# A two-layer conv / gating decoder trunk: the gating mixer's bf16 weight copies move from the first up-projection to the first down-projection, the other copies are cut in halves

## The diff under test

The 24 copies of mixer B's weights are taken out of up-projection 0 and put into down-projection 0, one in each unit from the fifth on, after the unit before it has finished on TensorE. The copies of the down weights, in both layers, are issued as two halves of 2,816 columns, each behind a weight group and type of its own, so that there are 32 in a layer in place of 16; a load of down weights waits for both halves.

```diff
 def up_pool(k, e, l):
-    casts = [(k.wdn_d[l * NCH + c], k.f_dn_d[l * NCH + c], ("wdn16", l, c)) for c in range(NCH)]
-    if l == 0:
-        casts += [(k.wb_d[8 * i + q], d[q], ("wb16", 8 * i + q)) for i, d in enumerate((k.b_v_d, k.b_u_d, k.b_o_d)) for q in range(8)]
+    casts = [(k.wdn_d[l * NCH + c][:, o:o + 2816], k.f_dn_d[l * NCH + c][:, o:o + 2816], ("wdn16", l, c, o)) for c in range(NCH) for o in (0, 2816)]

 def down_weights(k, e, l, n):
-    e.wait_ge(*k.at("wdn16", l, n % NCH))
+    e.wait_ge(*k.at("wdn16", l, n % NCH, 0))
+    e.wait_ge(*k.at("wdn16", l, n % NCH, 2816))

 def down_pool(k, e, l):
+    casts = [(k.wb_d[8 * i + q], d[q], ("wb16", 8 * i + q)) for i, d in enumerate((k.b_v_d, k.b_u_d, k.b_o_d)) for q in range(8)]
     for n in range(down_count(k, l)):
         T, c, p, w0, nw, s, wd = down_unit(k, l, n)
+        if l == 0 and n >= 4 and casts:
+            e.wait_ge(*k.at("dn", l, n - 1, 1))
+            dst, src, event = casts.pop(0)
+            cast(k, e, dst, src, *event)
         if c == 15 and T:
```

## The computation

```python
# D = 2048, D_FF = 5632, batch 2, 8192 positions, float32 inputs
for i in range(2):
    h = rmsnorm(x, norm_i)
    if i == 0:                      # short conv
        b, c, xs = split(h @ a_in, 3)
        x = x + (b * causal_dwconv3(c * xs, a_conv)) @ a_out
    else:                           # spatial gating in chunks of 128
        u, v = split(gelu(h @ b_in), 2)
        gate = tril(b_ws) @ rmsnorm(v) + b_bs
        x = x + (u * gate) @ b_out
    h = rmsnorm(x, f_norm[i])
    g, a = split(causal_dwconv3(h @ f_up[i], f_conv_w[i]) + f_conv_b[i], 2)
    x = x + (silu(g) * a) @ f_down[i]
return rmsnorm(x, final_norm)
```

## Baseline

| | |
|---|---|
| time, median of 3 | 5429.65 us (5301.43 to 6090.26) |
| the profiled execution's time | 5273.01 us |
| its span, slowest core | 5271.5 us |
| spans of the 8 cores | 5234.6 to 5271.5 us |
| TensorE (PE) busy | 5021.6 us, 95% |
| VectorE / GpSimd / ScalarE busy | 2740.8 / 2183.5 / 1775.2 us |
| up-projection 0, about | 1020 to 2090 us |
| down-projection 0, about | 2100 to 2735 us |
| mixer B, about | 2735 to 3470 us |
| GpSimd's DMA queue, whole span | 202.76 MB, 27.5% of the 16 DMA engines' time |

### Its profile

How to read it: one execution, slowest core, us unless ns; L and a number is a source line. 1 busy time by engine, 2 the same in 40 slices (tenths; PEclk the granted TensorE clock), 3 DMA queues, 4 the chain that set the end, 5 groups by cost and what they waited for, 6 DMA issues and landing times.

```text
span 5271.5 us, 95934 instructions; the slowest of 8 cores (5234.6 to 5271.5 us)
## 1 busy us (share of the span) xinstructions
PE 5021.6 (95%) x34586; PEld 3377.3 (64%) x34586; DVE 2740.8 (52%) x3741; ACT 1775.2 (34%) x3362; POOL 2183.5 (41%) x1981
## 2 busy tenths in 40 slices
PE   6999999799999999999999999979999999999998
PEld 3666666566666666666667677746666666666655
DVE  4655636777777777010124243577777777701112
ACT  2233321355555555000013223135555555500000
POOL 0055533667677777111100201156767767611111
PEclk9999999999999999999999999989999999999999
DMA  6256467698977766746553646559883322475898
GB/s 173 40 85 101 73 196 245 163 118 121 115 109 105 109 107 125 251 165 225 199 182 125 216 159 208 174 149 119 122 112 65 67 63 65 118 252 197 273 289 275
DMA packets 197811, 798.04 MB, mean 151 GB/s; under 512 B 20448, under 2 KB 73952, under 8 KB 149984
## 3 DMA queue, kind: packets, MB, share of 16 engines
q0 software_dynamic: 20704, 202.76, 27.5%
q1 hardware_dynamic: 134304, 303.86, 18.7%
q10 hardware_dynamic: 42336, 285.28, 16.4%
HBM read 854.19 MB, written 218.65 MB: 204 GB/s over the span
## 4 chain that ended last, share of the span: by engine, by line
PE 71%; DMA 9%; DVE 8%; POOL 5%; issue 4%; ACT 2%; DVEq 0%; SPq 0%; POOLq 0%; ACTq 0%; another core or an unknown queue 0%
PE ps L109 49%; PE ps L1377 21%; POOL X L1198 3%; DMA xb<-xs 3%; DVE Tg L1153 2%; DMA wA<-f_up 2%; DMA xw<-xa 1%; DVE h L912 1%; ACT s L1081 1%; POOL s L1198 1%; DMA mq<-mo 1%; DVE wA L974 1%; DMA xs<-xb 1%; DVE ps L1146 1%; DMA wo<-wo 1%
## 5 line engine op out<-in xcount | busy, mean ns | idle before, releaser
L109 PE MATMUL ps<-h,wA 128*128 128x344 bf16 x17808 | 2645.3, 311 | 107.7 <-ACT s L1081 66.4
L109 PEld LDWEIGHTS ps<-h,wA 128*128 128x128 bf16 x17808 | 1740.0, 98 | 1012.3 <-issue 156.6
L1377 PE MATMUL ps<-mB,wD 128*128 128x342 bf16 x8448 | 1239.4, 310 | 26.1 <-DMA wD<-wdn 16.7
L1377 PEld LDWEIGHTS ps<-mB,wD 128*128 128x128 bf16 x8448 | 829.2, 98 | 435.3 <-issue 31.1
L160 POOL TENSOR_TENSOR acc<-acc,sq 128x684 f32<-128x684 f32 (+4 forms) x182 | 283.1, 1556 | 1638.8 <-ACT sq L149 1638.8
L974 DVE TENSOR_TENSOR wA<-wA 128x1024 bf16<-128x1024 bf16 x530 | 575.6, 1117 | 74.7 <-DMA wA<-f_up 50.3
L1198 POOL TENSOR_TENSOR X<-X,c 128x344 f32<-128x344 f32 x528 | 558.3, 1057 | 85.3 <-ACT c L1081 12.2
L149 ACT ACTIVATE sq<-xb 128x684 f32<-128x684 f32 (+4 forms) x180 | 134.9, 749 | 1354.5 <-DVE xb L1432 861.1
L1432 DVE TENSOR_TENSOR xb<-xb,ps 128x684 f32<-128x684 f32 x80 | 69.2, 865 | 877.8 <-PE ps L1377 696.3
L1153 DVE SCALAR_TENSOR_TENSOR Ta<-ps,cst,Ta 128x684 f32<-128x684 f32 x528 | 478.6, 927 | 54.2 <-ACT Ta L1093 19.2
L1153 DVE SCALAR_TENSOR_TENSOR Tg<-ps,cst,Tg 128x684 f32<-128x684 f32 x528 | 478.3, 926 | 36.6 <-ACT Tg L1093 4.2
(11 more groups left out here) (101 smaller groups left out, 3477.6 us busy)
## 6 DMA issues: line engine op xcount, KB each, us to landing
wD<-wdn ACTq DMA_DIRECT2D x112, 1408.0 KB, 9.2
wA<-f_up POOLq DMA_DIRECT2D x84, 1024.0 KB, 10.7
wb<-wb ACTq DMA_DIRECT2D x72, 1024.0 KB, 5.2
mq<-mo SPq DMA_DIRECT2D x132, 342.0 KB, 8.2
wdn<-f_dn POOLq DMA_DIRECT2D x32, 1408.0 KB, 25.3
mB<-mq SPq DMA_DIRECT2D x24, 1197.0 KB, 14.7
xb<-xs SPq DMA_DIRECT2D x64, 342.0 KB, 8.9
xl<-xs SPq DMA_DIRECT2D x56, 343.0 KB, 6.0
```

The lines of the kernel that those rows point to most:

```text
L109: ins = e.do.matmul(out, l, r, start=(start and i == 0), stop=(i == len(pairs) - 1), skip_group_check=not start)
L1377: ins = e.do.matmul(k.bank(b, 0, NN), w[:, j * 128:(j + 1) * 128], down_row(k, p, j, c0, c0 + NN), start=(i == 0), stop=(i == NFC - 1))
```

## Forecast, written ahead of the run

TensorE was taken to bound the kernel on both sides; 15 us of stalls less 3 us gained made about 12 us slower. From the middle of 5273 and 5301 us it forecast 5300 us, range 5255 to 5440.

## On the chip

The edit cost 1.4% of the run time.

The change made the kernel slower, by less than 2%: the ratio of its time to the time before is 1.0138, with a 95% interval of 1.0091 to 1.0185, about 73 us. The median of its four runs is 5604.15 us (5357.53 to 5824.5) and that of four runs before 5365.54 us (5300.15 to 6090.26); both medians hold executions in which one die ran at a lower granted clock, which the ratio and the times given of the experiments leave out, and of the traces only that of the kernel with each moved copy as two DMAs is of such an execution (5587.03 us), with the lower clock outside down-projection 0: in that stage it is 0.93 on all eight cores, as after the change. The profiled execution took 5357.53 us, against 5273.01 us before: the two traces are 84.5 us apart.

What follows compares the result with a forecast made beforehand.

Steps and rivals of the forecast that it cites:

- the upper end: Whole kernel: 5440 us, top of the range 5255 to 5440 us, set for the spread of the times.
- Where the copies act: First up- and down-projection: TensorE bounds both, busy 950.67 of 970 and 620.18 of 630 us; copies touch only microseconds between.
- The sum of transfers: Down-projection 0, 24 units: 205 us of transfers already there plus 210 us of moved copies, 415 us in 315 us.
- The excess of 100 us: Down-projection 0: 415 us of transfers do not fit in the 315 us of 24 units.
- the copies would trail into the later units: Down-projection 0: transfers that do not fit in the 24 units make the copies run on into later units.
- about 26 us of lateness: Down-projection 0: what three PSUM pairs and three weight buffers were expected to hide.
- two short stalls at the bulk loads of hidden rows: Down-projection 0: stalls expected at the bulk loads, together 15 us, the whole cost counted.
- everything else lands later: Down-projection 0: other loads land later beside the copies; VectorE already waits 107.5 us in seven places for residual tiles.
- the strongest way to slower: Down-projection 0: full excess of 415 over 315 us stalls TensorE, clock dips on restart, about 5415 us; over 2% slower 0.07.
- The gain: First up-projection: halved copies let weight loads pass sooner, returning 3 us of TensorE's 4.0 us wait on weight sums.
- a wait that the forecast had put down as none of the copies' doing: First up-projection: TensorE's 22.8 us of waits on ScalarE's copies of partial sums, said to be hardly a wait for transfers.
- The forecast had read from the second up-projection: Second up-projection: with fewer copies, its own 16, TensorE idles more, 32.7 against 19.3 us in the first.

## Review

### Why the prediction was wrong

The main cause of the measured outcome: in the 24 units in which they are made, the moved copies and the stage's own transfers together ask the DMA engines for more time than a unit lasts, and the excess came out of TensorE's time almost in full. A copy took 8.0 us of all engines and a unit's own transfers 8.4 us; 16.4 us at the 0.95 that the engines reached is 17.3 us, and a unit went from 12.75 to 16.9 us. Down-projection 0 went from 621.8 to 732.9 us on the median core; with the same copies spread over every second unit it took 644.8 us.

The forecast was about 12 us slower, and about 73 us were measured. That the time still lay in its range of 5255 to 5440 us, and within 2% of before, is no merit of its sum: the upper end was put there for the spread of the times.

Point by point:

- Where the copies act, and that the up-projection would give little back: right in kind. TensorE was the bound on both sides, and taking 24 copies out of up-projection 0 returned nothing that could be shown.
- The sum of transfers, 205 us already there and 210 us of copies in 315 us of units: right. By the queues' shares, 23 copies (24.12 MB) took 0.415 x 440 = 183 us of all engines, 8.0 us each, and the other transfers of 25 units took 0.66 x 320 = 211 us before. After the change the same units' other transfers took 0.531 x 440 = 234 us, since each packet took some 15% longer beside the copies (0.51 against 0.59 us on the weight queue). That is 417 us of engine time in 26 units which had lasted 331 us before and now took 440. The excess of 100 us that the forecast worked out has the size of the loss of 111 us that was measured.
- The step that failed is the next one: that the copies would trail into the later units, that buffers hide "about 26 us of lateness", and that only two short stalls at the bulk loads of hidden rows, 15 us in all, would be left. The two stalls came, 9.6 and 16.4 us on core 1, but they are 26 of the 98 us for which TensorE idled in the stage: ten waits for weights (43.1 us) and one of 20.5 us for the sums of squares came on top. The copies did not trail. Each is issued only when TensorE has finished the unit before, and landed 18 to 19 us later, so one or two were under way, never the eight that would have made GpSimd wait, and every other load lost: weights landed in 23.7 us in place of 9.2, residual tiles in 29.8 in place of 9.3. That much of the sentence, "everything else lands later", was right. A buffer hides a delay that happens once; here each of 24 units was short of some 4 us. On core 1 that was felt 47 us after the first copy was issued, when TensorE first stood still. The sentence that named the strongest way to slower had the mechanism, with 5415 us; over 2% slower was given a chance of 0.07, and the likeliest case should have stood near it.
- The clock: the forecast's strongest case also had TensorE's clock dip as it restarts, and it did. Over the stage the granted clock averaged 0.93, between its levels of 2.4 and 1.2 GHz, where it had been 1.00, with idle stretches of up to 20 us in it. On core 1 the stage's 4,224 matmuls took 640.3 us against 613.7: 27 of the 119 us that this core lost in the stage show as longer matmuls, the others as waits. Whether a full clock would have shortened the stage, or only lengthened the waits, no run shows.
- The gain: 3 us were counted for the weight sums, whose wait hardly moved (5.4 before, 5.2 us after on core 1). 17 us came back in up-projection 0, most of it in a wait that the forecast had put down as none of the copies' doing: TensorE's waits for ScalarE's copies of partial sums fell from 21.0 to 7.8 us on core 1. With the copies of the down weights whole, and the mixer's still moved, they were 26.0 us and up-projection 0 took 1080.0 us, against 1058.2 with halves on the same chip (the kernel that copies in every second unit). It is the halving that paid, not the copies that left. Why is not separated: behind each weight group there are half as many bytes, and whole copies also held the engines longer for the same bytes. The forecast had read from the second up-projection that copies do not matter there, because with fewer of them it idles more; but on the core that was read it idled 30.5 us of the 500 us (3500 to 4000) that hold its 16 whole copies and the stage's start, and 2.2 of the 550 us behind them.

Two other explanations were tried and fell. Cutting each moved copy in two, which brought the mean packet from 22 to 3.6 KB, left the stage at 737.0 us. Doubling the residual tiles and loading three units ahead, although 44% of the chain of waits was load and store of these tiles, brought it to 745.0 us: TensorE's wait for weights grew from 43.1 to 81.2 us in their place. The Trainium skill, page "DMA: Bandwidth & Descriptors", section "Issuing engines are not separate DMA queues", says that transfers started by different engines all run on the same 16 DMA engines. The trace agrees: three queues at 41.5, 29.9 and 23.2% fill them to 0.95. The Trainium skill, same page, section "Queues, rings and completion order", says that an engine serves its queues in turn, a packet at a time. The run with smaller packets fits that in part: the copies came to land later (33 in place of 19 us) and the weights earlier (18.1 in place of 23.7 us), but the residual tiles did not (28.6 against 29.8 us), and the time stayed.

What stays open: whether the limit is in the DMA engines or in the HBM behind them, which the busy share of packets does not tell apart, and why the other packets grew 15% longer beside the copies. Neither was tried, nor were more weight buffers.

### What to carry to other kernels

Before moving background transfers to a quieter stage, divide: the transfer time that one step of that stage already carries, plus what is added to it, against the length of the step. If the sum is over, the engine that computes pays the excess. Here neither twice the residual buffers nor packets of a sixth of the size gave it back; a slower pace, one copy in two units, gave back 88 of 111 us. And the tensor at the head of the chain of waits in a saturated stage can be only the first victim: give it more buffers and look whether the wait goes away or moves.

### What the runs showed of the hardware

A DMA that copies a float32 matrix to bf16 in HBM held the engines longer in one shape than in another. From 1830 to 2030 us after the change GpSimd's queue carried only weight loads:

```profile
q0 software_dynamic: 1152, 8.39, 26.4%
wA<-f_up POOLq DMA_DIRECT2D x8, 1024.0 KB, 8.8
```

That is 0.264 x 200 / 8 = 6.6 us of all engines a load. From 1100 to 1400 us on core 1, GpSimd's queue moved 21.36 MB, the bytes of 12.1 loads and 12.1 half copies, in 0.450 x 300 = 135 us; less the loads, a half copy of 704 KB took some 4.6 us and two of them 9.2 us. With whole copies it moved 28.17 MB, 11.3 of each, in 0.834 x 300 = 250 us, so a whole copy of 1408 KB took some 15.5 us. These are estimates that put a load at 6.6 us in both. The engines were 0.97 full beside whole copies, and SyncE's packets took twice their time there, so a part of the 15.5 us is waiting; how much, no run shows. A half copy is cut into some 144 packets, after taking off the loads' 144 each, and a whole one into about 80, by the 6,656 packets that 64 halves have more than 32 whole copies. Smaller packets are not the rule, though: the mixer's copies of 1024 KB cost 8.0 us of engine time in one piece and, by 0.404 x 420 us for 21.67 MB, 8.2 us in two.

A DMA share of 0.95 alone was no sign of a stall either: with a copy in every second unit the engines moved 240 GB/s at 0.95 and TensorE stayed 98% busy (core 3), with one in every unit 210 GB/s at 0.95 and TensorE 80%.
